# Two pairs of split spreads joined in the mixer of a hybrid decoder kernel, with the weight products between them placed behind

**Profile.** How to read it: one execution, slowest core, us unless ns; L and a number is a source line. 1 busy time by engine, 2 the same in 40 slices (tenths; PEclk the granted TensorE clock), 3 DMA queues, 4 the chain that set the end, 5 groups by cost and what they waited for, 6 DMA issues and landing times.

```text
span 1249.2 us, 18634 instructions
## 1 busy us (share of the span) xinstructions
PE 1224.5 (98%) x7422; PEld 1010.0 (81%) x7422; DVE 575.9 (46%) x1447; ACT 246.2 (20%) x654; POOL 171.1 (14%) x242
## 2 busy tenths in 40 slices
PE   8999999999899999999999999999999999999997
PEld 6878877878688888888888787787877888888886
DVE  7866546642335333331179747465423443334212
ACT  3432315210100111110033324251101011111000
POOL 2012444030000000010000125421200000000000
PEclk9999999999899999999999999999999999999999
DMA  9433477495244444464444334774933444444440
GB/s 346 157 101 103 127 263 287 155 368 186 68 146 147 152 146 144 148 222 156 140 155 146 97 113 148 245 289 171 401 120 103 143 149 152 143 146 149 159 135 35
DMA packets 62485, 211.11 MB, mean 169 GB/s; under 512 B 8144, under 2 KB 9200, under 8 KB 57536
## 3 DMA queue, kind: packets, MB, share of 16 engines
q1 hardware_dynamic: 50832, 151.95, 37.6%
q0 software_dynamic: 11072, 57.62, 12.5%
q10 hardware_dynamic: 496, 0.36, 0.1%
HBM read 200.64 MB, written 9.25 MB: 168 GB/s over the span
## 4 chain that ended last, share of the span: by engine, by line
PE 94%; DVE 4%; issue 1%; ACT 1%; DMA 0%; SPq 0%; DVEq 0%; ACTq 0%
PE banks L549 78%; PE banks L1022 1%; PE banks L1052 1%; PE banks L944 1%; DVE arena L1619 1%; PE banks L969 1%; PE banks L693 1%; PE banks L651 0%; DVE arena L2012 0%; PE banks L985 0%; PE banks L849 0%; DMA arena<-in_x 0%; PE banks L1028 0%; PE banks L566 0%; PE banks L955 0%
## 5 line engine op out<-in xcount | busy, mean ns | idle before, releaser
L549 PE MATMUL banks<-arena 128*128 128x264 f32 x4512 | 1034.2, 389 | 5.6 <-DVE arena L1513 4.9
L549 PEld LDWEIGHTS banks<-arena 128*128 128x128 f32 x4512 | 854.2, 191 | 168.5 <-issue 11.9
L1145 ACT ACTIVATE arena<-banks 128x256 f32<-128x256 f32 (+9 forms) x230 | 80.4, 375 | 391.3 <-PE banks L549 293.1
L2107 DVE TENSOR_SCALAR arena<-arena 128x256 f32<-128x256 f32 x44 | 18.2, 415 | 130.2 <-ACT arena L1145 130.0
L2143 DVE SCALAR_TENSOR_TENSOR arena<-banks,arena 128x264 f32<-128x264 f32 x16 | 6.9, 433 | 133.4 <-PE banks L549 133.4
L2345 POOL COPY arena<-arena 128x2 f32<-128x2 f32 x44 | 13.6, 310 | 377.8 <-ACT arena L1145 276.1
L1959 DVE STREAM_TRANSPOSE arena<-arena 128x512 f32<-128x512 f32 x64 | 40.4, 678 | 0.0
L1176 ACT ACTIVATE arena<-banks 128x264 f32<-128x264 f32 x32 | 12.5, 390 | 141.4 <-PE banks L549 141.4
L1708 DVE SCALAR_TENSOR_TENSOR arena<-arena,banks 128x264 f32<-128x264 f32 x16 | 6.9, 430 | 66.3 <-PE banks L549 66.2
L1433 ACT ACTIVATE arena<-arena 128x256 f32<-128x256 f32 x44 | 18.4, 417 | 66.4 <-DVE arena L2109 66.4
L2114 DVE SCALAR_TENSOR_TENSOR arena<-arena 128x256 f32<-128x256 f32 x44 | 18.8, 426 | 26.2 <-ACT arena L1433 26.2
(11 more groups left out here) (445 smaller groups left out, 1073.5 us busy)
## 6 DMA issues: line engine op xcount, KB each, us to landing
arena<-in_weights SPq DMA_DIRECT2D x229, 512.0 KB, 3.5
arena<-in_weights SPq DMA_DIRECT2D x113, 256.0 KB, 3.3
arena<-in_s POOLq DMA_DIRECT2D x2, 2048.0 KB, 11.5
out_ss_o<-arena POOLq DMA_DIRECT2D x16, 256.0 KB, 3.0
arena<-in_mla_w POOLq DMA_DIRECT2D x4, 1024.0 KB, 6.9
arena<-in_c POOLq DMA_DIRECT2D x4, 512.0 KB, 6.8
out_sc_o<-arena POOLq DMA_DIRECT2D x16, 128.0 KB, 4.0
arena<-in_x SPq DMA_DIRECT2D x3, 264.0 KB, 4.4
```

The source lines that it names most:

```text
L549: mm = nc.tensor.matmul(dst, ring[:, at_:at_ + 128], rhs[:, j, :], start=(start and j == 0), stop=(stop and j == k - 1))
L1145: return A(dst, src, ACT.Copy, scale=scale)
L2107: link(ts(cv, fc[:, j % 3, 0:TP], w[0], par[:, Q_FB + j:Q_FB + j + 1], ALU.mult, ALU.add))
```

**Timings so far.**

- median of 3 runs: 1250.09 us (1249.0 to 1251.19)
- the profiled execution: its own time: 1251.37 us
- the profiled execution: span: 1249.2 us
- granted TensorE clock, mean: 0.992
- TensorE busy (PE): 1224.5 us, 98%
- VectorE busy (DVE): 575.9 us, 46%
- ScalarE busy (ACT): 246.2 us, 20%
- chain that ended last: PE 94%, DVE 4%, issue 1%, ACT 1%

**Task.**

```python
# gated delta rule, per chunk and head
q_dec = q * jnp.exp(G)[..., None]
o = q_dec @ S + QK @ v_new
S = exp(G_last) * S + k_dec^T @ v_new
# mLSTM, per chunk and head
m_r = jnp.maximum(F + m, D_max)
inter = jnp.exp(F + m - m_r)
P = jnp.exp(D - m_r[..., None]) * QK
num = inter[..., None] * (q @ C) + P @ v
```

**Change tried.** The four `bcE` spreads follow one another, and the half that stood after the second of them stands behind the fourth. The four `bcM` and the four `bcI` spreads follow one another as one run of eight, and the half between them stands behind the last. Readers, banks' rules and all operands stay as they are.

```diff
-    add("vT", 2, "V"); half(2); add("bcE", 2, "V"); half(1); add("bcE", 2, "V", 2); half(6)
+    add("vT", 2, "V"); half(2); add("bcE", 4, "V"); half(7)
...
-    add("bcM", 4, "V"); half(1); add("bcI", 4, "V"); half(1)
+    add("bcM", 4, "V"); add("bcI", 4, "V"); half(2)
...
                 for h in range(NH):
                     spread("bcE", h, R_EG, P, TT)
-                    if h == 1:
-                        half(1)
-                half(6)
+                half(7)
...
                 for h in range(NH):
                     spread("bcM", h, R_M, 0, TP)
-                half(1)
                 for h in range(NH):
                     spread("bcI", h, R_INT, P - NB, TT)
-                half(1)
+                half(2)
```

**After the run.** Run time stayed within half a per cent, up by 0.41%.

The kernel took 1254.88 us (median of 6 runs, 1253.96 to 1256.15), beside 1249.95 us before (6 runs, 1249.0 to 1251.19): a ratio of 1.0041, with a 95% interval of 1.0031 to 1.0051. That is slower by 4.9 us. The profiled execution of after is the longest of its six, 1256.15 us with a span of 1254.0 us and a mean granted clock of 0.990. That of before, at 1251.37 us, lies above its median too, and the two spans differ by 4.8 us, about as much as the medians do. In after, lines behind the change are 2 to 3 lower: the VectorE read of line 1826 is line 1823, that of line 1818 is 1815, and 1772 is 1769.

The account below looks back on a forecast made before the run. The prediction took TensorE's own work to set the end at both places. A loss of 1.25 us less a gain of 0.3 gave 0.95 us a layer, 1.9 in two: 1252.0 us, range 1249.8 to 1253.6.

Parts of the forecast that it names:

- First: At the bcE spreads: joining saves TensorE 0.6 us a layer, of which VectorE's inverse lets some 0.3 us through.
- Second: At the eight mLSTM spreads: TensorE waits for banks until VectorE ends the second bcM at 134.27, then needs some 0.4 us.
- Third: Behind the mLSTM spreads and halves: nothing waits, so nothing takes up the loss of about 1.25 us a layer.
- the fourth: Behind the last bcI spread: TensorE runs two halves in 3.64 to 3.76 us, through at about 138.4.
- The way to the other side: At the mLSTM spreads: earlier bank reads let the eight run nearly through; both joinings pay 0.5 to 0.6 us a layer, 1249.0 us.

**Why the prediction missed.**

Four steps were predicted, and the chain of waits bears out three of them in the main. First, joining the bcE spreads, which copy the decay factors to all partitions, was to save TensorE 0.6 us a layer, of which VectorE's inverse would let about 0.3 through. With this part alone TensorE gained 0.29 us in layer 1 between the start of these spreads and the blocks behind them, and had stood idle for 0.31 us until the inverse released them, so 0.6 us was about right. (The rows that the prediction shows give 2 x 1.98 - 3.64 = 0.32 us for the half that joins others, where it put about 0.2; the inverse sets the limit either way.) The time with this part alone, 1249.48 against 1250.01 us, is no difference that can be measured.

Second, the run of eight mLSTM spreads (four bcM, then four bcI) was to wait for banks until VectorE had read the second bcM spread, at 134.27 us, and to be through 0.4 us later, about 134.67. The halves behind it, pieces of independent weight products, start at 134.66 us. The wait is as predicted; that the moment fits so closely is in part luck, as that read ended at 133.76 + 0.34 = 134.10 us in the changed kernel and the last spread was through 0.56 us after it. Third, no wait close behind was to take the loss up: TensorE is 2.98 us late at the end of the halves (137.13 before, 140.11 after) and still 2.97 us late 17 us further on (154.40 and 157.37).

The step that failed is the fourth: that TensorE, once the spreads are through, "then runs two halves, 3.64 to 3.76 us". They took 5.45 us, because the granted clock fell from 1.00 to 0.50 (from 2.4 to 1.2 GHz) a little over a microsecond after TensorE had come out of the wait, and stayed there for most of the two halves. The prediction took the price of a half from rows at the full clock and did not ask what the clock would do behind a stretch in which eight spreads, 0.89 us of work where nothing holds them up, are drawn out over 2.74 us. The trace of the kernel before could have raised the question: at 264.68 us TensorE stands idle for 2.20 us there, the clock is at 0.50 from 268 us on, and the half behind takes 2.92 us. The fall at the spreads adds 5.45 - 3.76 = 1.69 us a layer, 3.4 in two. With it the predicted 1252.0 becomes 1255.4, beside the measured 1254.88. That these lie so close is in part luck: in the profiled pair the two layers lose 6.3 us at the mLSTM spreads and gain 0.5 at bcE, and some 1.0 us comes back elsewhere, above all from 267 us on, where the clock of the kernel before fell and that of the changed kernel did not.

**The main cause of the loss is the wait for PSUM banks that the run of eight mLSTM spreads brings, which TensorE pays for twice:** once as the wait (the eight spreads take 2.74 us where the two groups took 1.10), and once more as half the clock for the halves behind it (5.45 us where a run of two takes 3.76). With the wait taken out and the run of eight left as it is, by giving each head's two spreads one bank, the kernel took 1249.99 us (ratio 0.9998, interval 0.9988 to 1.0007), the spreads 0.89 us, and the clock stayed at 1.00 in both layers. With the wait put into the kernel before and nothing joined, it took 1255.02 us (ratio 1.0040, interval 1.0027 to 1.0052), and the clock fell. With the eight spreads joined alone it took 1256.89 us, and the clock fell.

The fall is not an accident of the one profiled execution. In the profiled executions of the three kernels with the wait it stands at this place in both layers, six times out of six, and in those of the three without it not once out of six. The mean granted clock of all runs points the same way, though it counts falls elsewhere in the program too: its median is 0.994 in 21 runs of the kernel before (0.992 to 0.996) and 0.991 in the six of after (0.990 to 0.992). The Trainium skill's page "TensorE: Matmul & The Clock Gate", section "A second HAM failure mode: psum-queue depth-cycling", tells of a kernel that turned through PSUM banks, idled briefly between groups of matmuls, and saw its clock go back and forth between the two levels. By that rule the wait for banks here would cost clock too, and the trace agrees: 0.50 from 136 to 139 us in the changed kernel, 1.00 there in the kernels without the wait.

The way to the other side that the prediction named, bank reads coming earlier so that the spreads run through, did not happen in the changed kernel. Giving each head's two spreads one bank brings it about, and the 1249.99 us of that kernel can be told neither from the 1249.0 us named for this case nor from the time before. Before the change a half among the thin spreads took 1.98 us (132.72 us), and a half between products with weights of 128x128 took 1.78 (127.62 us). The Trainium skill's page "TensorEngine Tiling (Array Packing)", section "Key Properties", says that a change of the tiling mode drains TensorE. These rows fit that, with 0.20 us more for the half among spreads, whose weights have 4 rows, but no run separates a drain from other causes. The kernel with shared banks does save 0.40 us at this place in layer 1 (132.08 to 137.13 us before, 5.05 us; 133.07 to 137.72 us there, 4.65 us), but 0.8 us in two layers is below the 0.1% that these runs can tell apart.

**What to carry to other kernels.**

A piece of independent work between two groups of small products is not only filler: here it gave VectorE the time to read the banks that the second group needed. Before such pieces are moved together, count the banks that the joined run claims against the banks in the turn, and see when the reader of each gets to it. A wait of TensorE should be priced with the clock of the work behind it: the loss here was about double the wait (3.14 against 1.64 us in layer 1). The windows of the trace before are the place to look for what the clock did behind other waits of the same kernel.

**What was not expected of the hardware.**

The clock did not fall during the wait but after it, with TensorE already back on full products: full products resume at 134.66 us and the clock falls shortly before 136 in the changed kernel, at 135.14 and 136 in the one with the wait alone. In the latter TensorE had idled for 1.61 us before, and the clock then stood at 0.50 in every microsecond from 136 to 142. A run of sixteen thin matmul instructions with no wait, 0.89 us long, left the clock at 1.00.

Nor does every idle stretch cost clock, and its length alone does not decide it. At the place further on in layer 1 where TensorE stands idle in all these kernels, the clock stayed at 1.00 behind 1.66 us in the changed kernel and behind 1.93 us in each of three others (bcE joined alone, the mLSTM spreads joined alone, shared banks), and fell behind 2.20 us in the kernel before and towards the end of 2.48 us in the one with the wait alone. Beside them stands the fall behind 1.61 us above, with thin spreads ahead of the wait. What makes the difference is not shown.
